# Four page numbers read into registers ahead of the wait for a page buffer

**Trace summary.** One profiled execution on the slowest core, in us unless ns is written; L12 is line 12 of the kernel. 1 busy time (PEld: TensorE's weight loads), 2 busy tenths in 40 slices (PEclk: granted clock), 3 DMA queues, 4 the chain that ended last, 5 costly groups with the idle time before them and its releaser, 6 DMA issues.

```text
span 1418.6 us, 27166 instructions
## 1 busy us (share of the span) xinstructions
PE 1352.9 (95%) x10651; PEld 1256.1 (89%) x10651; DVE 712.7 (50%) x1102; ACT 494.0 (35%) x653; POOL 105.0 (7%) x172
## 2 busy tenths in 40 slices
PE   7999999998688899999999999999999999999998
PEld 6987777774466689999999999999999999999997
DVE  7633432324333437746455555555564646455556
ACT  6322222213221225633333334343333333333334
POOL 5038200001000003100000000000000000000003
PEclk9999999998899999999999999999999999999999
DMA  9779999997989854544444444444444444444442
GB/s 353 298 302 380 412 413 410 410 382 254 405 330 412 341 211 177 193 164 166 169 168 163 163 164 170 168 163 163 164 167 170 164 163 164 166 171 164 163 163 97
DMA packets 91750, 334.13 MB, mean 236 GB/s; under 512 B 10465, under 2 KB 10466, under 8 KB 91426
## 3 DMA queue, kind: packets, MB, share of 16 engines
q1 hardware_dynamic: 91682, 333.22, 63.0%
HBM read 327.77 MB, written 5.40 MB: 235 GB/s over the span
## 4 chain that ended last, share of the span: by engine, by line
PE 85%; DMA 5%; DVE 4%; SPq 3%; issue 2%; ACT 1%; DVEq 0%; ACTq 0%
PE banks L1338 26%; PE banks L1339 26%; PE banks L1340 25%; PE banks L1402 3%; DMA w_raw<-in_weights 3%; PE banks L1418 3%; DVE w_lo L808 1%; SPq L422 1%; DMA vpage<-in_cache_v 1%; SPq L436 1%; ACT w_hi L553 1%; DMA kpage<-in_cache_v 1%; PE banks L1346 1%; PE banks L1488 0%; SPq L426 0%
## 5 line engine op out<-in xcount | busy, mean ns | idle before, releaser
L808 DVE TENSOR_TENSOR w_lo<-w_raw,w_hi 128x1024 fp32r<-128x1024 f32 x360 | 442.7, 1235 | 542.6 <-ACT w_hi L553 541.9
L1338 PE MATMUL banks<-hh,w_hi 128*128 128x288 f32 x2176 | 651.2, 299 | 25.2 <-DVE w_lo L808 19.2
L1339 PE MATMUL banks<-hl,w_hi 128*128 128x288 f32 x2176 | 648.3, 298 | 0.0
L1340 PE MATMUL banks<-hh,w_lo 128*128 128x288 f32 x2176 | 645.6, 297 | 0.0
L553 ACT ACTIVATE w_hi<-w_raw 128x1024 fp32r<-128x1024 f32 x360 | 379.4, 1058 | 695.6 <-PE banks L1340 459.1
L1338 PEld LDWEIGHTS banks<-hh,w_hi 128*128 128x128 f32 x2176 | 414.2, 190 | 51.0 <-issue 40.0
L1339 PEld LDWEIGHTS banks<-hl,w_hi 128*128 128x128 f32 x2176 | 414.4, 190 | 0.1
L1340 PEld LDWEIGHTS banks<-hh,w_lo 128*128 128x128 f32 x2176 | 413.3, 190 | 0.0
L1340 PE MATMUL banks<-ah,w_lo 128*128 128x288 f32 x704 | 207.8, 295 | 0.0
L1339 PE MATMUL banks<-al,w_hi 128*128 128x288 f32 x704 | 207.4, 295 | 0.0
L1338 PE MATMUL banks<-ah,w_hi 128*128 128x288 f32 x704 | 206.6, 293 | 0.5 <-DVE al L1171 0.5
(11 more groups left out here) (163 smaller groups left out, 523.0 us busy)
## 6 DMA issues: line engine op xcount, KB each, us to landing
w_raw<-in_weights SPq DMA_DIRECT2D x360, 512.0 KB, 3.2
kpage<-in_cache_k SPq DMA_DIRECT2D x128, 512.0 KB, 6.9
vpage<-in_cache_v SPq DMA_DIRECT2D x120, 512.0 KB, 7.1
kpage<-in_cache_v SPq DMA_DIRECT2D x8, 512.0 KB, 7.8
out_y_prompt<-yt SPq DMA_DIRECT2D x4, 512.0 KB, 3.5
xT<-in_x SPq DMA_DIRECT2D x3, 576.0 KB, 8.8
out_k_new<-z SPq DMA_DIRECT2D x1, 1152.0 KB, 6.6
out_v_new<-z SPq DMA_DIRECT2D x1, 1152.0 KB, 8.9
```

Source lines behind the costliest of these rows:

```text
L808: V.tensor_tensor(w_lo[:, s, :], w_raw[:, s, :], w_hi[:, u, :].bitcast(F32), ALU.subtract).then_inc(lo_ready, 1)
L1338: PE.matmul(o, wh, xh[:, c, :], start=start and i == 0, stop=False)
L1339: PE.matmul(o, wh, xl[:, c, :], start=False, stop=False)
L1340: last = PE.matmul(o, wl, xh[:, c, :], start=False, stop=stop and i == len(chunks) - 1)
```

**Old kernel.**

| what | us or share |
|---|---|
| median of 3 runs | 1420.48 us |
| the profiled execution, its own time | 1420.67 us |
| its span in the trace | 1418.6 us |
| TensorE matmul busy, share of the span | 1352.9 us, 95% |
| chain that ended last: TensorE, DMA, VectorE | 85%, 5%, 4% |
| chain that ended last: SP's issuing queue (SPq) | 3% |
| page transfers: keys, values (two buffers' names) | 128, 120 + 8 |
| key page, value page: median from issue to landing | 6.9 us, 7.1 us |
| weight tile: median from issue to landing | 3.2 us |

**Reference program.**

```python
k_past = cache_k[page_table].reshape(DB, past, H, D)
...
k_mean = jnp.mean(kb.astype(jnp.float32), axis=2)
idx, valid = moba_select(qh, q_pos, k_mean)
...
phys = page_table[bi[..., None], lp]
v_sel = cache_v[phys, :, hi[..., None], :].reshape(DB, H, Tn, KS, MOBA_BLOCK, D)
...
x = x + jnp.concatenate([a, p.astype(a.dtype)], axis=-1) @ w_out
h2 = rmsnorm(x, norm2_g)
x = x + (jax.nn.silu(h2 @ w_gate) * (h2 @ w_up)) @ w_down
```

**Change tried.** Before, each page's number was read from the table in SBUF into a register right before its transfer was issued, behind the wait for the buffer. After, the four numbers of a unit are read first, then SP waits for the buffer, then the four transfers are issued. For the first sixteen pages, which have no wait for a buffer, the four numbers of a unit are read ahead of the unit's first page. The order of the transfers and the waits stay.

```diff
-            def page(pool, b, n):
-                e = NPAGES * b + n
-                idx = sp.value_load(pages[0:1, bass.ds(e, 1)], min_val=0, max_val=pool.shape[0] - 1)
+            def numbers(pool, n):
+
+                e = NPAGES * (n // NQUADS) + 4 * (n % NQUADS)
+                return [sp.value_load(pages[0:1, bass.ds(e + g, 1)], min_val=0, max_val=pool.shape[0] - 1)
+                        for g in range(4)]
+
+            def page(pool, idx):
                 return pool[bass.ds(idx, 1), :, :].rearrange("a t n -> (a t) n")
...
             def load_k(n):
 
+                idx = numbers(ck, n)
                 sp.wait_ge(qk_done, n - 1)
                 for g in range(4):
-                    load_k_page(n, g)
+                    load_k_page(n, g, idx[g])
...
             def load_v(n):
 
+                idx = numbers(cv, n)
                 if n < NQUADS * NB - 2:
                     sp.wait_ge(v_done, n - 1)
                 else:
                     sp.wait_ge(qk_done, n + 1)
                 for g in range(4):
-                    load_v_page(n, g)
+                    load_v_page(n, g, idx[g])
...
-            first_pages = iter([(load_k_page, 0, g) for g in range(4)] + [(load_k_page, 1, g) for g in range(4)]
-                               + [(load_v_page, 0, g) for g in range(4)] + [(load_v_page, 1, g) for g in range(4)])
+            first_pages = iter([(load_page, n, g, idx) for load_page, pool in ((load_k_page, ck), (load_v_page, cv))
+                                for n in range(2) for g, idx in enumerate(numbers(pool, n))])
```

More of the change, by code:

```diff
@@ L418, in _, with load_k_page, load_v_page @@
             sp.wait_ge(pages_in, 16)
-            def page(pool, b, n):
-                e = NPAGES * b + n
-                idx = sp.value_load(pages[0:1, bass.ds(e, 1)], min_val=0, max_val=pool.shape[0] - 1)
+            def numbers(pool, n):
[3 more added lines that the diff above has]
+            def page(pool, idx):
                 return pool[bass.ds(idx, 1), :, :].rearrange("a t n -> (a t) n")
-            def load_k_page(n, g):
-                sp.dma_start(kpage[:, n % 2, g, :], page(ck, n // NQUADS, 4 * (n % NQUADS) + g)
-                             ).then_inc(k_in[n % 2], 16)
+            def load_k_page(n, g, idx):
+                sp.dma_start(kpage[:, n % 2, g, :], page(ck, idx)).then_inc(k_in[n % 2], 16)
             def load_k(n):
+                idx = numbers(ck, n)
                 sp.wait_ge(qk_done, n - 1)
                 for g in range(4):
-                    load_k_page(n, g)
-            def load_v_page(n, g):
-                sp.dma_start(v_unit(n)[:, g, :], page(cv, n // NQUADS, 4 * (n % NQUADS) + g)
+                    load_k_page(n, g, idx[g])
+            def load_v_page(n, g, idx):
+                sp.dma_start(v_unit(n)[:, g, :], page(cv, idx)
                              ).then_inc((v_in if n < NQUADS * NB - 2 else v_late_in)[n % 2], 16)
             def load_v(n):
+                idx = numbers(cv, n)
                 if n < NQUADS * NB - 2:
@@ L465, in _ @@
                 for _ in range(PAGES_AT[k]):
-                    load_page, n, g = next(first_pages)
-                    load_page(n, g)
+                    load_page, n, g, idx = next(first_pages)
+                    load_page(n, g, idx)
             for k in range(KVU_FIRST):
```

**Estimate beforehand.** DMA was taken to bound most of the first 490 us, TensorE the rest. Refilling at two places gave 1.5 to 2.3 us, weaker places as much again: 3.5 us in sum, so 1417 us, range 1410.5 to 1422.

**Outcome.** The kernel needs nearly the same time, 0.45% more.

The change makes the kernel slower: 1426.99 us after (median of 20 runs, 1421.52 to 1430.29) against 1420.08 us before (20 runs, 1417.03 to 1424.0). The ratio is 1.0045, with a 95% interval of 1.0034 to 1.0057. The profiled execution of after has a span of 1426.8 us, 8.2 us more than that of before.

A forecast was written before the change was run, and what follows sets the result against it.

The forecast's parts named there:

- such places: Where the queue ran dry because SP waited for a buffer, such as 346 us: only there can the change pay, 3.5 us in sum.
- The way to the other side: Burst pages ahead of a weight tile or value unit, four reads holding back ready transfers: 1425 us; slower by over 0.3%, chance 0.10.
- The step at SP: At 346 us: 0.5 us a page instead of 1.10, first page about 0.6 us sooner, fourth about 2.4 us sooner.
- The step from there to time: Faster queue filling recovers a third to a half of 4.5 us lost at two places: 1.5 to 2.3 us.
- two places where the queue refills: From 347 to 350 us at 205 GB/s and 472 to 478 us at 195, against 399 when full: 4.5 us lost.
- weaker places: Two or three, such as the fourth pages of other units: as much again as the 1.5 to 2.3 us.
- nothing was won in the rate: From 160 to 330 us, DMA share 1.00 at 399 GB/s: an earlier page only stands longer in the queue, no gain.

**Why the prediction was wrong.**

**The main cause.** The kernel became 0.45% slower because SP reads all sixteen numbers of the first pages in a row, ahead of the fifth weight tile, which goes out at 25.34 instead of 16.38 us. TensorE has only four tiles by then and stops for 8.0 us, and starts again at half its clock. With this part of the change alone the kernel took 1426.79 us, ratio 1.0056; with the rest of the change alone 1417.78 us, ratio 0.9986; with sixteen unused reads added to the kernel before at the same place 1428.55 us, ratio 1.0063.

**The step that failed.** The forecast said that the change can pay only where the queue has run dry because SP waited for a page buffer, and it summed such places: 1417 us, within 1410.5 to 1422. It gave the start of the kernel no term at all, for gain or for cost. The diff holds the numbers of the first sixteen pages in a list, though, and a list is built in full where it stands. A read of 0.56 us, taken sixteen times, is 9 us in which SP issues nothing. It came when the DMA engines had nothing left to do (0 GB/s from 18 to 20 us) and TensorE lived on four tiles. The missing term was 8.0 us of stop and about 2.3 us of half clock, less 1.5 us of waits that the kernel before had on its own: 8.8 us by this sum, and 8.62 us by the weight tile that left at 64.68 instead of 56.06 us. Of such a lag not all has to last: with eight reads ahead of the tile instead of sixteen it was 7.49 us at the same place, and the kernel took 1422.22 us, ratio 1.0020.

**The way to the other side.** The forecast named it as four reads that hold back transfers whose buffer is already free, and bursts that stand ahead of weight tiles, for 1425 us. Reads did hold back transfers that could have gone, and the harm came from the sixteen at the start. Four reads do it too: with the later units' reads moved alone, the first page of the third key unit left 2.71 us behind the weight tile ahead of it instead of 1.09 us. But the fourth page was not later for it, and that kernel shows no slowdown. That 1425 us lies near the measured 1427 us is luck, as the way there was another.

**The gain in the steady part.** The step at SP was right. A page goes out every 0.52 us (forecast 0.5, before 1.10), and the first page of a unit that SP waited for leaves 0.57 us sooner (forecast 0.6). The step from there to time was too large. The forecast took 1.5 to 2.3 us from two places where the queue refills. In the one at 472 us the DMA moved 264 GB/s over 6 us, against 195 in the kernel before and 213 in the kernel with only the first sixteen reads moved: 0.31 to 0.41 MB more, 0.8 to 1.0 us at 399 GB/s. In the one at 347 us it moved 249 GB/s instead of 205, but with only the first sixteen reads moved it was 253 there, so nothing of this is shown to come from the change. That leaves about 1 us of the 1.5 to 2.3 us, which the forecast had then doubled for weaker places and put at 3.5 us. The kernel with only the later units' reads moved took 0.14% or 2.0 us less, with an interval from 4.1 us gained to 0.3 us lost, and the one that reads the first sixteen four at a time, with the same steady part, 0.13% less, 0.9971 to 1.0004. So the size is not settled and a gain is not shown. From 160 to 330 us the queue was full before and after, at 399 GB/s, and nothing was won in the rate, as forecast.

**The clock.** The stops that followed a late fifth tile, of 8.0 us with sixteen reads ahead of it and of 4.0 us with eight, ended at a granted clock of 0.50. With eight the clock fell once more from 47 to 50 us, behind a wait of 2.3 us. The kernel before lost 2.75 us in pieces between 28 and 40 us, 1.45 us the longest, and kept 1.00. The page "TensorE: Matmul & The Clock Gate" of the Trainium skill, section "What's actually happening", states that an idle array falls from 2.4 to 1.2 GHz and knows no level between; the trace agrees, with a granted clock of 0.50 and a matmul every 0.24 us behind the stop of 8.0 us, and 1.00 and 0.13 us later.

**What to carry to other kernels.**

Ask of every read, check or address that is moved ahead of a wait what now stands behind it in the same queue. Hoisting is free while the engine would wait anyway, and delays the next transfer by its full length where that was ready to go. The delay costs time where an engine then runs out of work: the fifth weight tile 8.96 us late stopped TensorE for 8.0 us, and the sixth tile 2 us late cost nothing that can be measured. In a program that writes a program, a list or a generator decides where instructions land: here two brackets were worth about 8 us by the ratios to the kernel before (1.0045 with the list, 0.9987 with the generator, measured in different rounds). The page "DMA: Bandwidth & Descriptors" of the Trainium skill, section "Rules for kernel authors", advises to issue a DMA early and to wait for it late; the reads of this change did that for pages and undid it for the fifth weight tile, which a wait of 8.0 us shows.

**What the runs showed of the hardware.**

- Reading one number from SBUF into a register, with its arithmetic and its bounds, took SP 0.56 us in a row of sixteen (8.96 us): the load about 0.27 us, the register work 0.15 us, the rest in small steps between them. The issue of a 512 KB transfer took 0.33 us. A page number costs more of SP's time than the transfer that it names.
- A page table of 128 numbers took 9.84 us from issue to landing, as the last but one of the first transfers, while the DMA engines worked at a share of 1.03 and moved 423 GB/s. Until it landed nothing that was placed behind its wait could go, in the kernel before either.
